# Fourier stage of a two-block model: sums turned later, waits by token tile, copies ahead of weight splits

## The diff under test

1. The turns of part 2 of the modulation, on TensorE and on VectorE (`ada_cols`), and their places in `GROUPS`, move from between `dft1` and `dft2` to behind output tile 1.
2. TensorE waited for the splits of all six token tiles and for the four PSUM pairs before the first matmul of `dft2`. Now it waits for the tiles that each weight tile needs, and for the PSUM pair of each block j before that block's first product.
3. ScalarE makes the four copies of x out of PSUM after two weight copies of upper parts instead of after all four; the other two follow.
4. VectorE frees the PSUM pair of block j after its last sum and difference has ended, not after the lower part has been taken.

```diff
--- before.py
+++ after.py
@@ -182,11 +182,12 @@
         g(("dft1", t))
         if t == 3:
             sums(0, 2)
-    turns(0, 2)
     for j in range(4):
         g(("dft2", j))
     for m in range(KT_D):
         g(("out1", m))
+        if m == 1:
+            turns(0, 2)
         if m == 5:
             sums(0, 3)
         if m == 6:
@@ -1037,7 +1038,7 @@
                 full(g)
                 nc.scalar.activation(HH1[:].rearrange("p j n -> p (j n)")[:, t * TW:(t + 1) * TW], pair(g),
                                      ACT.Copy).then_inc(u_hi, 1)
-            for i in range(4):
+            for i in range(2):
                 ahead(TILE["dft", i])
             Y1 = (S0, S1, S2, S3)
 
@@ -1048,6 +1049,8 @@
             for j in range(4):
                 act.wait_ge(dft_x, j + 1)
                 nc.scalar.activation(Y1[j][:, NX // 2:NX], pair(GROUP["dft2", j])[:, NX // 2:NX], ACT.Copy).then_inc(dft_even, 1)
+            for i in range(2, 4):
+                ahead(TILE["dft", i])
             for j in range(4):
                 g = GROUP["dft2", j]
                 full(g)
@@ -1637,6 +1640,8 @@
                         return
                     x_update(GROUP[kind, m], m, layer, 2, n, order=order)
                     products_beside((kind, m))
+                    if kind == "out1" and m == 1:
+                        ada_cols(0, 2)
                     if kind == "out1" and m == 5:
                         sums_out(0, 3)
                     if kind == "out1" and m == 6:
@@ -1710,13 +1715,11 @@
                   .then_inc(ps_free[g % 4], 1)
                 if t == 3:
                     sums_out(0, 2)
-            ada_cols(0, 2)
 
             def dft_lower(j):
                 dve.wait_ge(mix_hi, 4 + j + 1)
                 nc.vector.tensor_tensor(GL1[:, 4 + j, :], Y1[j][:, 0:N1], GH1[:, 4 + j, :].bitcast(F32), ALU.subtract)\
                   .then_inc(dft_ready, 1)
-                nc.vector.sem_inc(ps_free[GROUP["dft2", j] % 4], 1)
 
             def sum_and_difference(y, at, n, u):
 
@@ -1732,6 +1735,8 @@
                 g = GROUP["dft2", j]
                 dve.wait_ge(dft_even, 4 + j + 1)
                 sum_and_difference(Y1[j], NX, NC // 2, pair(g)).then_inc(dft_out, 1)
+                dve.wait_ge(dft_out, j + 1)
+                nc.vector.sem_inc(ps_free[g % 4], 1)
                 if j:
                     dft_lower(j - 1)
             dft_lower(3)
@@ -2349,19 +2354,18 @@
                 if t == 3:
                     ada_sums(0, 2)
 
-            ada_turn(0, 2)
-            for t in range(6):
-                g = GROUP["dft1", t]
-                pe.wait_ge(ps_free[g % 4], turn(g) + 1)
             U = [x[:].rearrange("p j n -> p (j n)").rearrange("p (t j a f) -> p t j a f", t=6, j=4, a=2) for x in H1]
-            for j in range(4):
-                empty(GROUP["dft2", j])
             for i in range(4):
                 tile = TILE["dft", i]
                 weights(tile)
+                n, at, halves = (2 * P, 2 * P * i, (2 * (1 - i), 2 * (1 - i) + 1)) if i < 2 else (P, NX + P * (i - 2), (7 - i,))
+                for t in halves:
+                    g = GROUP["dft1", t]
+                    pe.wait_ge(ps_free[g % 4], turn(g) + 1)
                 for j in range(4):
                     g = GROUP["dft2", j]
-                    n, at, halves = (2 * P, 2 * P * i, (2 * (1 - i), 2 * (1 - i) + 1)) if i < 2 else (P, NX + P * (i - 2), (7 - i,))
+                    if i == 0:
+                        empty(g)
                     for h, t in enumerate(halves):
                         for a in range(2):
                             for p, (w, u) in enumerate(parts(tile % 4, U)):
@@ -2380,6 +2384,8 @@
 
             for m in range(KT_D):
                 project(GROUP["out1", m], TILE["out1", m], (GH1, GL1), N1, ready=mixed if m == 0 else None, cut="out1" if m == KT_D - 1 else None)
+                if m == 1:
+                    ada_turn(0, 2)
                 if m == 5:
                     ada_sums(0, 3)
                 if m == 6:
```

## The program it belongs to

```python
def _conv_fourier_mixer(h, w_in, conv_w, w_out):
    b, L, _ = h.shape
    u = h @ w_in
    a_x, a_c, a_b, f = jnp.split(u, [CONV_CH, 2 * CONV_CH, 3 * CONV_CH], axis=-1)
    a_y = a_b * _conv3(a_c * a_x, conv_w)
    fg = f.reshape(b, L, FOURIER_CH // FOURIER_GROUP, FOURIER_GROUP).astype(jnp.float32)
    f_y = jnp.fft.fftn(fg, axes=(1, 3), norm="ortho").real
    f_y = f_y.reshape(b, L, FOURIER_CH).astype(h.dtype)
    return jnp.concatenate([a_y, f_y], axis=-1) @ w_out

def first_block(...):
    ...
        sx1, cx1, gx1, sx2, cx2, gx2 = jnp.split((cond_x @ ada_w[i] + ada_b[i])[:, None, :], N_MOD, axis=-1)
        ...
        hx = _modulate(_rms(x, norm_mix_g[i]), sx1, cx1)
        if i % 2 == 0:
            x = x + gx1 * _conv_fourier_mixer(hx, ab_w_in[j], ab_conv_w[j], ab_w_out[j])
            if not last:
                hc = _modulate(_rms(ctx, norm_mix_g[i]), sc1, cc1)
                ctx = ctx + gc1 * _conv_fourier_mixer(hc, ab_w_in[j], ab_conv_w[j], ab_w_out[j])
        ...
        x = x + gx2 * _mlp(_modulate(_rms(x, norm_mlp_g[i]), sx2, cx2), mlp_w1[i], mlp_w2[i])
```

## The kernel as it stood

| | |
|---|---|
| time, median of 3 runs | 2253.91 us (2249.55 to 2254.88) |
| profiled execution, its own time | 2250.32 us |
| span of its trace | 2248.2 us |
| TensorE matmul busy | 2123.2 us (94%) |
| VectorE busy | 1233.0 us (55%) |
| ScalarE busy | 798.2 us (36%) |
| GpSimd busy | 676.0 us (30%) |
| mean granted TensorE clock | 0.97 |

### Its profile

The page is one execution under the profiler, slowest core; times in us unless marked ns, Lnnn a source line. Parts: engine busy times, 40 slices in busy tenths (PEclk is TensorE's granted clock), DMA queues, the critical chain, the costliest instruction groups (busy, mean ns, idle before and its releaser), DMA issues. The chain is left out here.

```text
span 2248.2 us, 33187 instructions
## 1 busy us (share of the span) xinstructions
PE 2123.2 (94%) x13462; PEld 1828.1 (81%) x13462; DVE 1233.0 (55%) x1623; ACT 798.2 (36%) x1299; POOL 676.0 (30%) x314
## 2 busy tenths in 40 slices
PE   5998999999999998998999999999999896999987
PEld 3888888888888886898877888888998685988866
DVE  5885777544465537772854322223789425067762
ACT  4213242221222215443863333223323633255542
POOL 1322323222222222322983444444030223300002
PEclk9999999999999999999999999999998897999999
DMA  8343415233242311232222323333222010221111
GB/s 307 130 151 123 150 46 176 79 103 112 84 156 96 122 57 57 70 67 62 32 58 75 110 88 95 98 94 94 67 84 66 11 57 29 85 65 58 57 46 39
DMA packets 74954, 199.93 MB, mean 89 GB/s; under 512 B 25296, under 2 KB 26576, under 8 KB 74832
## 3 DMA queue, kind: packets, MB, share of 16 engines
q1 hardware_dynamic: 73648, 197.60, 28.1%
q10 hardware_dynamic: 1184, 0.61, 0.1%
HBM read 194.51 MB, written 2.10 MB: 87 GB/s over the span
## 5 line engine op out<-in xcount | busy, mean ns | idle before, releaser
L845 POOL TENSOR_TENSOR WL<-raw,WH 128x1024 fp32r<-128x1024 f32 x215 | 524.4, 2442 | 1282.4 <-ACT WH L942 1282.3
L942 ACT ACTIVATE WH<-raw 128x1024 fp32r<-128x1024 f32 x260 | 273.9, 1056 | 488.3 <-PE ps L2175 458.7
L2175 PE MATMUL ps<-HH,WH 128*128 128x512 f32 (+2 forms) x1560 | 417.7, 333 | 4.2 <-DVE HL L1974 2.5
L2175 PE MATMUL ps<-HH,WL 128*128 128x512 f32 (+2 forms) x1560 | 416.7, 333 | 0.0
L2175 PE MATMUL ps<-HL,WH 128*128 128x512 f32 (+2 forms) x1560 | 415.8, 332 | 0.0
L2175 PEld LDWEIGHTS ps<-HH,WH 128*128 128x128 f32 x1560 | 250.5, 188 | 38.0 <-DVE HL L1974 2.7
L2175 PEld LDWEIGHTS ps<-HL,WH 128*128 128x128 f32 x1560 | 250.4, 188 | 32.0
L2175 PEld LDWEIGHTS ps<-HH,WL 128*128 128x128 f32 x1560 | 250.2, 188 | 30.8
L2175 PE MATMUL ps<-GH,WH 128*128 128x512 f32 (+1 forms) x900 | 268.4, 353 | 3.0 <-issue 3.0
L2175 PE MATMUL ps<-GH,WL 128*128 128x512 f32 (+1 forms) x900 | 268.6, 354 | 0.0
L2175 PE MATMUL ps<-GL,WH 128*128 128x512 f32 (+1 forms) x900 | 267.7, 353 | 0.0
(11 more groups left out here) (288 smaller groups left out, 3407.7 us busy)
## 6 DMA issues: line engine op xcount, KB each, us to landing
raw<-stream SPq DMA_DIRECT2D x260, 512.0 KB, 3.6
ring<-stream SPq DMA_DIRECT2D x80, 512.0 KB, 3.7
ADA<-stream SPq DMA_DIRECT2D x4, 2048.0 KB, 19.2
XT<-rpb SPq DMA_DIRECT2D x128, 24.0 KB, 2.3
XT<-xT SPq DMA_DIRECT2D x1, 2048.0 KB, 8.7
out<-XT SPq DMA_DIRECT2D x8, 256.0 KB, 2.0
V1s<-V SPq DMA_DIRECT2D x6, 256.0 KB, 4.6
XT<-ctxT SPq DMA_DIRECT2D x1, 1024.0 KB, 11.2
```

The lines of the kernel that those rows point to most:

```text
L845: nc.gpsimd.tensor_tensor(WL[:, slot, :], raw[:, slot, :], WH[:, slot, :].bitcast(F32), ALU.subtract).then_inc(lo_done[slot], 1)
L942: nc.scalar.activation(WH[:, slot, :], raw[:, slot, :], ACT.Copy).then_inc(hi_done[slot], 1)
L2175: ins = nc.tensor.matmul(pair(g)[:, at], lhs, x[:, k, cols], start=first, stop=last)
```

## Forecast, written ahead of the run

TensorE was taken to set the pace. Gains of 3.0 - 0.95 + 3.0 + 3.3 = 8.4 us, less about half a microsecond, gave 2253.9 - 7.9 = 2246.0 us, range 2241.0 to 2251.0.

## On the chip

| | before | after |
|---|---|---|
| median, 12 runs each, taken in turns | 2254.84 us (2249.3 to 2256.98) | 2246.72 us (2243.14 to 2251.56) |
| profiled execution, its own time | 2250.32 us | 2243.14 us |
| span of its trace | 2248.2 us | 2241.0 us |

What follows compares the result with a forecast made beforehand.

Steps and rivals of the forecast that it cites:

- The first gap: Ahead of the token step: without the turns and with waits by tile, 3.0 us less; the turns' 0.95 us returns behind output tile 1.
- That TensorE is the bound here: Around the change TensorE is busy 45.00 of 45.00 us from 235 to 280 us; time is won only where it idles or slows.
- The second gap: Ahead of the first output tile: 2.96 us idle closes with copies of x ahead and the accumulator freed earlier, 3.0 us less.
- The clock: Half clock behind both idle stretches costs together some 3.3 us; most expected back, the least sure part; without it 5 us gain.
- Half a microsecond taken off for new small waits: An allowance of about half a microsecond, subtracted from the expected gain, for new small waits in the changed kernel.
- The way to slower: Beside output tile 1: if VectorE falls behind on sums, output tile 4 waits, the clock drops, about 2262 us; slower 0.04.

Runs made afterwards that it cites:

- run 6: Not a run label: words from "one kernel can run 6, 11 or 14 matmuls at half clock at its start"; no change or time belongs to it.

## Review

### Why the prediction was right

The forecast was 2246.0 us, with 2241.0 to 2251.0 as its range; measured were 2246.72 us against 2254.84 before, ratio 0.9969 (0.9961 to 0.9976). The terms for the two gaps and the clock were right to 0.3 us in the stage they are about. That the whole time also came out within 0.7 us is partly luck: the median of the kernel before was 2254.84, 2254.07 and 2252.19 us in the three sets of runs, and against the lowest of them the gain would be 5.5 us and not 8.1.

The main cause: TensorE stood still twice in the Fourier stage of the kernel before, 2.06 us ahead of the token step (`dft2`) and 2.96 us ahead of output tile 0 (the first of `out1`), and ran at half clock behind each. The first gap is 3.0 us with the turns, the small matmuls that turn the summed modulation into columns, which stood in it. The length of the stage is taken from the first split copy, ScalarE's first copy of a result of the channel step (`dft1`), to the reciprocal of the norm behind the eight output tiles. Neither stretch was a wait for data that the next matmuls needed; they came from one wait for everything, and from copies that stood in line behind weight copies. With the two causes taken away one at a time in the kernel before, the stage became 3.38 us shorter (waits by tile and block alone) and 4.64 us shorter (early copies and early freeing alone); the whole change makes it 8.28 us shorter (106.05 to 97.77 us).

**That TensorE is the bound here, so that its idle time counts in full.** Right for the stage itself. Behind it the two traced executions kept the gain, 6.9 to 7.2 us from 1170 us to the end, after an input phase that was 1.36 us longer in the changed kernel. That they did so is a matter of the clock in later stages, which was alike in these two (0.93 in both from 840 to 865 us). In the kernel before with early copies and early freeing alone it was 0.73 there, and its trace ended 1.5 us later than that of the kernel before although its Fourier stage was 4.64 us shorter.

**The first gap: 3.0 us, less 0.95 us for the moved turns.** Right in size: 3.20 us and 0.90 us measured. The step that failed is inside it: the prediction took it from the row of the matmul behind the gap that VectorE's copy of the turned sums ended the wait, and counted on the turns being gone. With the turns late but all waits ahead of the token step, that step began 11.16 us after the first split copy, exactly as in the kernel before, after 2.85 us idle that the split of the last token tile ended. So the turns had cost nothing where they stood, and by estimate, as it was not run, moving them alone would have added their 0.9 us behind output tile 1. With the turns at their old place and waits by tile, the stage took 97.98 us against 97.77 for the whole change: the waits by tile earn this term, and the move is worth 0.2 us. The sum came out the same, as it charged the moved turns their 0.95 us against a gap of 3.0 us that held them.

**The second gap: 3.0 us, by early copies and early freeing.** Right: 2.96 us. Nearly all of it is the copies. With the copies late again and freeing early, 2.08 us of idle time stood ahead of output tile 0 and the stage was 4.86 us longer; with freeing late and copies early the gap was 0.20 us and the cost 0.39 us. And late freeing did not mean behind the lower part of the block: TensorE started 0.13 us after that operation began, in the kernel before too (220.61 and 220.74 us).

**The clock: 3.3 us back.** Measured between the two traces: 1.47 + 1.55 = 3.0 us. The granted clock went from 0.86 and 0.92 in the two stretches behind the gaps to 1.00. This was called the least sure term, with reason. Of the six idle stretches of 2.06 to 2.96 us seen at these two places in the traces, five were followed by 1.2 GHz (0.50 in the rows) and one, of 2.85 us, was not; where it came it cost 1.3 to 2.6 us beside the idle time. The Trainium skill, "TensorE: Matmul & The Clock Gate", Part 1, says that in three measured kernels the gate's events showed half and full clock alone. The rows of this stage agree: 0.50 and 1.00, and mixtures where a stretch holds the change. The same part says that one kernel can run 6, 11 or 14 matmuls at half clock at its start, from run to run. No run here shows this for the gaps, as each kernel was traced once; what the traces show is no loss after an idle stretch of 2.85 us in one kernel, and a loss of 2.6 us after one of 2.08 us in another.

**Half a microsecond taken off for new small waits.** It failed: nothing of it was seen. The stage became 8.28 us shorter where the sum without this term gave 8.4, and the 0.12 us between them is less than the 0.3 us by which the clock term was too large. The term was a guess without a row behind it.

**The way to slower, output tile 4 waiting for the pair of the turned sums.** It did not happen. VectorE copied the turned sums at 240.04 us, when TensorE was about to end output tile 2; tile 4 starts a further tile later, and TensorE was busy for 45.00 us of 45.00 from 235 to 280 us.

What stays open: how often each idle stretch meets the half clock, and how much of the 8.1 us between the medians is this stage. Each kernel was traced once, and the interval of the ratio reaches from 5.4 to 8.8 us. The mean granted clock of the single runs shows how much else moves the time. The changed kernel, without the gaps, has seven runs at 0.970 or 0.971 (2243.14 to 2247.21 us) and five at 0.967 (2246.79 to 2251.56); the kernel before has, in the 57 of its runs whose clock is listed, taken beside the kernels of the experiments, 31 at 0.969 to 0.971 (2249.05 to 2254.07) and 26 at 0.966 to 0.968 (2254.11 to 2257.19). A median moves with the share of runs in each group. Within either group every run of the changed kernel is shorter than every run of the kernel before, so the gain itself does not hang on this; its size in the whole time does.

### What to carry to other kernels

When the row behind a gap names one releaser, list all waits that stand at that point before moving any work: here taking the named one away left the start of the next step where it was, to 0.01 us, as the wait for the last token tile's split held it just as long. Splitting one wait for everything into waits by what each product reads closed it and made the move needless. And read a late start on an engine that is mostly idle from its queue: four copies of 0.4 us each stood behind two weight copies that waited for TensorE, and this order cost the TensorE-bound stage 2.2 us by a later start and, with the clock fallen, 2.6 us more. Judge such a change by the stage between two fixed operations: the whole time moved by up to 8.4 us between runs of the changed kernel alone, as much as the gain, and the traces show a clock that differed in stages the change does not touch.

### What the runs showed of the hardware

Idle stretches of TensorE as short as 2.06 us, amid a stage that is otherwise dense, were followed by the half clock: twice out of twice at 2.06 us, twice out of twice at 2.96 us, once at 2.08 us, not at 2.85 us. Length alone does not order them. Ahead of the two stretches of 2.06 us TensorE had run only the turns, eight matmuls of 4 columns in 0.95 us; ahead of the others it was busy with matmuls of 128 or 256 columns. The clock can fall inside the idle stretch itself (0.72 from 213.5 to 215.5 us, with the last matmul begun at 213.23 and the next at 215.58), and it can fall after the restart: in the kernel before the row at 199.42 opens the token step, and the slow matmuls run from 200.2 to 203.4 us. In the kernel before with early copies and early freeing alone the step opens at 200.44 and the half clock lasts from 201.5 to 204.9 us.
